# A decoder layer on eight cores: norm roots, RG-LRU tiles, SwiGLU banks, down projection and GELU restructured

## The chip, the cores and the metric

The kernel runs on all eight cores of one Trainium2 chip. Each core computes one of eight batch elements, with its own copy of the weights' reads and without talking to the others. The metric is the device time of the slowest core, in microseconds (us).

## What is computed

For each core, x is [2048, 1024] and p is [2048, 256]. All matmul operands are bf16 on the chip; the weights lie in HBM as float32 and are converted while they are loaded.

```python
h = rms_norm(x, g_mix);  z = h @ w_in + b_in        # 512 (S5) + 1024 (RG-LRU) + 2 x 1024 (gates)
y_a = s5_mixer(z_a)          # diagonal complex scan; z = gelu(y); z * sigmoid(z @ w_glu + b_glu)
y_b = rglru_mixer(z_b)       # causal conv of 4, r and i gates, a = exp(c*r), h = a*h + sqrt(1-a^2)*i*x
x = x + (sigmoid(g_a) * (y_a @ w_a_out) + sigmoid(g_b) * (y_b @ w_b_out)) @ w_o
h2 = rms_norm(x, g_ffn)
x = x + (silu(h2 @ w_ffn_gate) * (h2 @ w_ffn_up)) @ w_ffn_down        # hidden 2816
gate = sigmoid(rms_norm(x, g_ple_gate) @ w_ple_gate + b_ple_gate)
x = x + gate * rms_norm(p @ w_ple, g_ple)
return rms_norm(x, g_final)
```

## The kernel before

The 2048 rows are worked in four blocks (b = 0 to 3) of 512. The program is written by hand for each engine. `order()` (L40) makes one list of steps (kind, block, i, j), and every engine walks through this list and does its own part of each step, so the list is the order of work on every queue: PE (TensorE), ACT (ScalarE), DVE (VectorE), POOL (GpSimd) and SP. Semaphores join them. While block b goes through merge, FFN and embedding, the scan of block b+1 is woven in: `at` holds extra steps by slot and `beside()` puts them behind a step. Block 0's scan has nothing to run beside.

The kinds of steps that the change and the prediction touch:

- `xl`, `xs`, `xt`: load a 128-row tile of x, its RMS norm, and its transpose to `hm`. `ns`, `nt`: the same for the residual `x_res`, twice a block. `pe`/`pa`: the embedding p @ w_ple and its norm. `px`, `pf`: gate and final norm, then the store.
- Each norm is a Square with accumulation on ACT (L802, L872, L893, L911), a Sqrt on ACT, a reciprocal on DVE and one scaling pass on DVE.
- `ub`, `lc`, `ri`, `ld`, `le`: RG-LRU, one tile of 128 channels at a time, eight tiles: projection, convolution (L1077 to L1083), gates (tanh, then two Exp at L836 and L837), min and sqrt (L841), scan (L1100) and POOL's cast to bf16 (L578). `lru_buf` borrows four buffers from the other `hm`.
- `ua`, `bi`, `sxm`, `sxa` to `sxd`, `sym`, `sya`, `syb`, `syc`, `bo`, `glm`, `gle`: S5 in two halves. `bi` and `bo` rearrange rows by way of DRAM (`u_rows`, `z_rows`). GELU is a Square (L845), a pass, a Tanh (L849) and a pass.
- `mg`: for each of 8 column tiles, gate a, y_a product, gate b, y_b product (28 matmuls), two tanh on ACT, three passes on DVE. `wo`: output projection, two banks a tile.
- `ffm`, `ffe`: one of 22 chunks of the FFN: 16 matmuls into a gate bank and an up bank; Silu on ACT out of the gate bank, product on DVE (L1205). `dnm`, `dne`: down projection, four row tiles in four banks, all of a half in step.
- PSUM has eight banks: `bank_table` gives the S5 two, the rest of the scan a ring of two, and everything else a ring of four.
- Weights come as slabs of 512 KB (bf16) into nine slots, issued by POOL (L524) at the step whose matmul frees the slot; a slab cannot be issued before the slab nine places earlier is used up.

ScalarE holds one set of function tables at a time; the build puts an ACT_TABLE_LOAD before a function that the loaded set lacks.

## Time and profile before

| | before |
|---|---|
| median of 3 runs | 1536.05 us (1535.62 to 1538.97) |
| profiled execution, slowest core | span 1537.6 us (cores: 1518.8 to 1537.6) |
| PE busy | 1097.2 us, 71% (5440 matmuls) |
| DVE busy | 711.1 us, 46% (1154) |
| ACT busy | 657.1 us, 43% (938), of which the two largest groups of table loads 92.4 and 37.2 us |
| POOL busy | 224.0 us, 15% (337) |
| mean granted clock of TensorE | 0.852 of 2.4 GHz |
| slab loads (software queue) | 132.24 MB, 53.2% of the 16 DMA engines' span |
| moved in all | 174.41 MB, mean 113 GB/s |

The page shows one execution on its slowest core. Busy times of PE overlap the pipeline's drains. "Granted clock" is the share of 2.4 GHz that TensorE was allowed; a share of 0.5 is 1.2 GHz. The DMA share is the mean busy share of 16 engines and can read a little over 1.

### The profile page before, as it was taken

To read this page: it belongs to the slowest core of one execution; us is meant where nothing else is said; L and a number is where in the kernel's file an instruction comes from. 1 tells how busy PE (TensorE), PEld (TensorE's weight loads), DVE (VectorE), ACT (ScalarE), POOL (GpSimd) and SP (SyncE) were. 2 spreads that over 40 slices of the span, in tenths; PEclk is the share of its full clock that TensorE was granted. 3 is DMA by queue.
4 is the path that set the end of the run, shared out by engine and by line. 5 is a ranking of instruction groups with operands and counts; after the bars stand their busy time and mean duration, and the time that the engine had idled before them with its cause. 6 is when DMAs were issued, how large, how long until landed. Compare 5 with 4: busy or idle time off the path is not lost.

```text
span 1537.6 us, 17632 instructions; the slowest of 8 cores (1518.8 to 1537.6 us)
## 1 busy us (share of the span) xinstructions
PE 1097.2 (71%) x5440; PEld 486.3 (32%) x5440; DVE 711.1 (46%) x1154; ACT 657.1 (43%) x938; POOL 224.0 (15%) x337
## 2 busy tenths in 40 slices
PE   0321534876995896988487987997587959789965
PEld 0100312332442342433233432443233423344431
DVE  4485383326755235755344325664363045232125
ACT  2421542525555447226366346145365064131036
POOL 2047001110121110110111101121011101111100
PEclk9655755997897998987799998997799979999977
DMA  9400302995655794995547784977465819999831
GB/s 180 92 14 1 61 14 51 188 161 95 96 87 93 145 167 88 205 172 97 92 81 138 137 152 89 216 133 132 68 108 87 142 24 180 193 158 152 127 64 55
DMA packets 87579, 174.41 MB, mean 113 GB/s; under 512 B 41088, under 2 KB 45248, under 8 KB 87488
## 3 DMA queue, kind: packets, MB, share of 16 engines
q0 software_dynamic: 38672, 132.24, 53.2%
q1 hardware_dynamic: 48816, 41.04, 9.5%
q8 instruction: 47, 0.77, 0.2%
q14 instruction: 44, 0.36, 0.1%
HBM read 292.88 MB, written 12.58 MB: 199 GB/s over the span
## 4 chain that ended last, share of the span: by engine, by line
PE 45%; DVE 14%; ACT 13%; issue 12%; DMA 10%; POOL 3%; SPq 2%; DVEq 1%; ACTq 0%; POOLq 0%
PE ps L611 27%; PE ps L734 10%; DMA slot<-wall 4%; ACT L765 2%; PE ps L714 2%; DMA dtab<-s5d 2%; DMA w<-u_rows 2%; ACT xnf L872 1%; PE ps L685 1%; ACT L836 1%; ACT ftmp L765 1%; PE ps L756 1%; DVE hm L1100 1%; DVE lcx L1083 1%; DVE ftmp L1237 1%
## 5 line engine op out<-in xcount | busy, mean ns | idle before, releaser
L611 PE MATMUL ps<-h,slot 128*128 128x512 bf16 x1408 | 345.0, 406 | 62.4 <-ACT ftmp L765 56.2
L524 POOL DMA_DIRECT2D slot<-wall x260 | 138.2, 534 | 1023.1 <-PE ps L611 696.7
L611 PE MATMUL ps<-hm,slot 128*128 128x512 bf16 x896 | 234.4, 413 | 67.5 <-ACT hm L765 42.6
L611 PEld LDWEIGHTS ps<-h,slot 128*128 128x128 bf16 x1408 | 142.8, 103 | 260.2 <-issue 121.5
L1205 DVE TENSOR_TENSOR hid<-ftmp,ps 128x512 bf16<-128x512 f32 x88 | 60.4, 686 | 254.0 <-ACT ftmp L765 174.0
L734 PE MATMUL ps<-slot,hid 128*128 128x512 bf16 x704 | 154.1, 379 | 0.0
L611 PEld LDWEIGHTS ps<-hm,slot 128*128 128x128 bf16 x896 | 91.6, 104 | 191.9 <-issue 105.6
L765 ACT ACT_TABLE_LOAD x72 | 92.4, 1283 | 77.3 <-POOL A L578 45.5
L765 ACT ACTIVATE ftmp<-ps 128x512 f32<-128x512 f32 x120 | 69.5, 596 | 79.5 <-PE ps L611 77.5
L765 ACT ACTIVATE ftmp<-ps,hcol 128x512 f32<-128x512 f32 x64 | 43.1, 687 | 120.5 <-PE ps L611 120.4
L734 PEld LDWEIGHTS ps<-slot,hid 128*128 128x128 bf16 x704 | 68.5, 98 | 81.4 <-issue 0.5
L1180 DVE SCALAR_TENSOR_TENSOR ftmp<-ftmp,ps 128x512 f32<-128x512 f32 x64 | 43.4, 686 | 101.7 <-PE ps L611 91.7
L872 ACT ACTIVATE xnf<-x_res 128x1024 bf16<-128x1024 f32 x32 | 33.7, 1054 | 109.3 <-PE ps L734 78.1
L765 ACT ACTIVATE hm<-ps,hcol 128x512 f32<-128x512 f32 x64 | 40.6, 686 | 92.9 <-PE ps L638 86.3
L1083 DVE SCALAR_TENSOR_TENSOR lcx<-a2r,colp_sb,lcx 128x512 f32<-128x512 bf16 (+1 forms) x96 | 74.9, 780 | 10.4
L714 PE MATMUL ps<-slot,hid 128*128 128x512 bf16 x256 | 61.0, 393 | 18.1 <-DMA slot<-wall 10.3
L638 PE MATMUL ps<-lcx,wr_sb 128*128 128x512 bf16 x32 | 14.3, 448 | 82.0 <-DVE lcx L1083 82.0
L1210 DVE TENSOR_TENSOR x_res<-x_res,ps 128x512 f32<-128x512 f32 x32 | 20.9, 683 | 112.0 <-PE ps L734 112.0
L756 PE MATMUL ps<-slot,h 128*128 128x512 bf16 x256 | 72.5, 435 | 0.0
L841 ACT ACT_TABLE_LOAD x29 | 37.2, 1283 | 75.4 <-DVE hm L1092 75.3
L618 PE MATMUL ps<-ident_bf,xnf 128*128 128x128 bf16 x256 | 24.8, 257 | 57.1 <-DVE xnf L1201 57.1
L611 PE MATMUL ps<-w,w_glu_sb 128*128 128x512 bf16 x64 | 22.5, 519 | 57.0 <-DMA w<-z_rows 57.0
(168 smaller groups left out, 1420.0 us busy)
## 6 DMA issues: line engine op xcount, KB each, us to landing
slot<-wall POOLq DMA_DIRECT2D x220, 512.0 KB, 7.2
slot<-wall POOLq DMA_DIRECT2D x32, 384.0 KB, 13.9
stmp<-x SPq DMA_DIRECT2D x16, 512.0 KB, 9.3
x_res<-x SPq DMA_DIRECT2D x16, 512.0 KB, 23.3
...
```

The lines of the kernel that those rows point to most:

```text
L524: e.dma_start(out=slots[n % NSLOT][:, 0:size], in_=src[:, 0:size]).then_inc(dslab[n % NSLOT], 16)
L611: mm = e.matmul(bank, lhsT=w[:, c0 + k * step:c0 + k * step + 128], rhs=rhs(k), start=(k == 0), stop=(k == kt - 1))
L618: mm = e.transpose(out=bank[:, k * 128:(k + 1) * 128], in_=src[:, k * 128:(k + 1) * 128], identity=ident_bf[:])
L714: mm = e.matmul(bank, lhsT=blk(hid, k)[:, i * 128:(i + 1) * 128], rhs=w[:, (k % 4) * 512:(k % 4 + 1) * 512], start=(k == 0), stop=(k == 7))
L734: mm = e.matmul(bank, lhsT=blk(hid, k)[:, tt * 128:(tt + 1) * 128], rhs=w[:, (k % 4) * 512:(k % 4 + 1) * 512], start=(k == 0), stop=(k == 21))
L756: e.matmul(bank, lhsT=blk(h2, k)[:, i * 128:(i + 1) * 128], rhs=w[:, (k % 4) * 512:(k % 4 + 1) * 512], start=(k == 0), stop=False)
L765: e.activation(out=out, in_=in_, func=func, **kw).then_inc(drained[at[group][0]], 1)
L841: e.activation(out=lru_buf(b, 3), in_=lru_buf(b, 3), func=AF.Sqrt, bias=one_col, scale=1.0).then_inc(lru_a, 1)
L872: e.activation(out=xnf[:, (j % 2) * D:(j % 2 + 1) * D], in_=xr_tile(j), func=AF.Square, accum_out=stat[:, w:w + 1]).then_inc(ns_a, 1)
L1083: e.scalar_tensor_tensor(out=acc if k < 3 else xcb[i % 2], in0=ub[:, k:k + TB], scalar=col(C_CONVW + 8 * k + i), in1=acc, op0=ALU.mult, op ...
L1180: e.scalar_tensor_tensor(out=t, in0=t, scalar=1.0, in1=bank_of((name, b, i)), op0=ALU.add, op1=ALU.mult).then_inc(drained[at[(name, b, i)] ...
L1205: e.tensor_tensor(out=blk(hid, i), in0=F(i % 4), in1=bank_of(("fu", b, i)), op=ALU.mult).then_inc(drained[at[("fu", b, i)][0]], 1)
```

## The change

The diff renames much; its core is this.

1. **Roots.** Sqrt on ACT and the reciprocal on DVE go. New steps `xq`, `nq`, `pq`, `fq` do the Square on ACT, and POOL computes (mean + eps) to the power -0.5 in two instructions. Three memsets of the statistics go.
2. **RG-LRU in pairs.** `ri` only does the two tanh. A new step `lg` does two tiles at once, function by function. `ld`'s first pass is now `lt`; its min/negate pass is a ReLU on ACT. `le` works on a pair. `lru_buf` takes two more buffers in `ftmp`.
3. **Banks.** The FFN has six banks (three chunks) and the scan's ring moves to banks 0 and 1 during it. `wo`, `e` and `pg` are groups of two banks, emptied by one 1024-wide instruction each. The tanh of `pg` is written back into its banks.
4. **FFN start.** The first three chunks are done in two halves of 256 columns (`ffh`), the first as soon as two of four transposes are there.
5. **Down projection.** `dnm` does the first 12 of 22 row blocks for all four tiles, `dnt` the last 10 tile by tile, so the tiles end one after another.
6. **GELU** is one ACT instruction (Gelu_apprx_tanh); its result is half of what stood there, and the scales behind it change with it.
7. **Order.** The scan's steps lie at other slots; `glm` and `gle` move from the FFN into the down projection; the last `px` and `pf` of a block are done in the next block's first `mg`; `x_res` is loaded at the fourth `mg`. Weight slabs are laid out in pairs of tiles (64 slabs a block, 66 before, the same bytes) and POOL issues each two steps later in the list.

```diff
-                elif kind == "xs":
...
-                    e.activation(out=rcol[:, i:i + 1], in_=stat[:, i:i + 1], func=AF.Sqrt, bias=eps_col, scale=1.0 / D).then_inc(xs_a, 1)
+            def root(ready, c):
+                e.wait_ge(*ready)
+                e.tensor_scalar(out=rcol[:, c:c + 1], in0=stat[:, c:c + 1], scalar1=1.0 / D, scalar2=EPS, op0=ALU.mult, op1=ALU.add).then_inc(root_p, 1)
+                e.wait_ge(root_p, 2 * roots[steps[n]] + 1)
+                e.tensor_tensor(out=rcol[:, c:c + 1], in0=rcol[:, c:c + 1], in1=half_col, op=ALU.pow).then_inc(root_p, 1)
...
+                elif kind == "lg":
...
+                    for m in tiles:
+                        e.wait_ge(*drain_of(("r", b, m)))
+                        e.activation(out=lru_buf(b, m, 2), in_=lru_buf(b, m, 0), func=AF.Exp, bias=dcol[:, 8 + m:9 + m], scale=dcol[:, 8 + m:9 + m]).then_inc(lru_a, 1)
+                    for k, m in enumerate(tiles):
+                        e.activation(out=lru_buf(b, m, 2), in_=lru_buf(b, m, 2), func=AF.Relu, bias=one_col, scale=-1.0).then_inc(lru_a, 1)
+                    for m in tiles:
+                        e.activation(out=lru_buf(b, m, 0), in_=lru_buf(b, m, 0), func=AF.Exp, bias=dcol[:, m:m + 1], scale=dcol[:, m:m + 1]).then_inc(lru_a, 1)
+                    for k, m in enumerate(tiles):
+                        e.activation(out=lru_buf(b, m, 2), in_=lru_buf(b, m, 2), func=AF.Sqrt).then_inc(lru_a, 1)
...
-                    e.activation(out=w, in_=y, func=AF.Square).then_inc(gsq_a, 1)
-                    e.activation(out=w, in_=w, func=AF.Tanh, scale=GELU_C * GELU_K).then_inc(gth_a, 1)
+                    e.activation(out=u_groups(i), in_=v3(S(2 * (i % 2))), func=AF.Gelu_apprx_tanh).then_inc(gout_a, 1)
...
+        if kind in ("fg", "fu"):
+            return 2 + (2 * g[2]) % 6 + (kind == "fu"), 1
...
-        issue_at.setdefault(dn_steps[end - 1] if isinstance(end, int) else step_of[end], []).append(n)
+        issue_at.setdefault((dn_steps[end - 1] if isinstance(end, int) else step_of[end]) + 2, []).append(n)
...
+            plan(n, (("D4", (("glm", 0),)), ("D5", (("gle", 0), ("glm", 1), ("gle", 1))), ("D6", (("gle", 2), ("gle", 3)))))
```

The order of a scan beside blocks 1 and 2 (slots M: `mg`, W: `wo`, F: FFN chunk, D: down projection):

```diff
+            plan(n, (("M1", (("sxm", 0),)), ("M2", (("sxa", 0), ("ub", 0))), ("M3", (("sxb", 0), ("ub", 1))), ("M4", (("sxc", 0), ("lc", 0))), ("M5", (("sxd", 0), ("lc", 1))),
+                     ("M6", (("sym", 0), ("sya", 0), ("sya", 1), ("syb", 0), ("syb", 1))), ("M7", (("ub", 2), ("ub", 3), ("ri", 0), ("bo", 0))),
+                     ("W0", (("ri", 1), ("lg", 0))), ("W1", (("lt", 0), ("lt", 1))), ("W3", (("le", 0),)),
+                     ("F3", (("lc", 2),)), ("F4", (("lc", 3),)), ("F5", (("ri", 2), ("ub", 4))), ("F6", (("ri", 3), ("lt", 2), ("lt", 3))),
+                     ("F7", (("lg", 1), ("ub", 5), ("lc", 4))), ("F8", (("lc", 5),)), ("F9", (("le", 1), ("ub", 6))),
...
```

## Rows read from the trace of the kernel before

**Rows 1.** Windows by stage: us, each engine's busy us, PEclk, DMA share, GB/s

```profile
0.00:262.60 262.60, 74.84 (x609) 36.10 (x610) 146.41 (x231) 90.69 (x120) 65.30 (x52) 0.65 0.30 57
262.60:336.70 74.10, 64.06 (x305) 28.88 (x303) 24.38 (x39) 32.68 (x45) 10.09 (x19) 0.95 0.90 171
336.70:397.90 61.20, 40.12 (x239) 18.29 (x239) 41.27 (x75) 26.98 (x37) 4.86 (x9) 0.80 0.57 102
397.90:523.20 125.30, 99.28 (x452) 43.39 (x451) 66.04 (x112) 72.04 (x89) 19.02 (x31) 0.86 0.60 101
523.20:613.20 90.00, 75.88 (x361) 33.34 (x360) 33.38 (x52) 46.41 (x81) 11.08 (x21) 0.92 0.74 134
613.20:680.60 67.40, 62.39 (x353) 28.59 (x354) 45.72 (x84) 17.81 (x27) 11.15 (x19) 0.92 1.04 192
680.60:736.20 55.60, 44.54 (x223) 20.89 (x224) 29.27 (x48) 28.25 (x39) 5.93 (x10) 0.82 0.63 114
736.20:859.80 123.60, 87.20 (x356) 35.84 (x355) 53.61 (x89) 68.91 (x84) 15.83 (x28) 0.88 0.56 98
859.80:950.60 90.80, 76.44 (x361) 33.10 (x359) 33.34 (x52) 46.15 (x81) 11.07 (x21) 0.92 0.74 127
...
1278.30:1334.50 56.20, 50.52 (x225) 22.14 (x226) 22.39 (x32) 15.09 (x22) 7.98 (x16) 0.97 1.03 199
1334.50:1372.80 38.30, 30.69 (x144) 13.84 (x145) 12.34 (x18) 14.03 (x21) 3.62 (x7) 0.87 0.97 163
1372.80:1438.40 65.60, 65.60 (x305) 29.75 (x304) 13.07 (x19) 11.36 (x19) 10.03 (x19) 1.00 0.93 149
1438.40:1537.60 99.20, 68.73 (x297) 29.34 (x295) 33.52 (x49) 37.33 (x65) 5.28 (x10) 0.83 0.37 74
```

The busy times stand in the order PE, PEld (weight load), DVE, ACT, POOL.

**Rows 2.** Waits of the whole span: who waited for whom, us, times, longest

```profile
DVE hid L1205 <- ACT ftmp L765: 174.0, 39, 23.8
...
POOL slot L524 <- PE ps L747: 101.8, 3, 40.7
...
PE ps L611 <- DMA w<-z_rows: 57.0, 4, 15.7
```

**Rows 3.** Timeline of ACT in block 0's FFN: start, us, what

```profile
397.94 1.27 ACT L765 ACTIVATE hm<-ps,hcol 128x512 f32<-128x512 f32 x2 [2.49 <-PE ps L638]
399.23 1.28 ACT L836 ACT_TABLE_LOAD   x1
400.53 0.82 ACT L836 ACTIVATE hm<-hm,dcol 128x512 f32<-128x512 f32 x1
...
402.07 1.28 ACT L765 ACT_TABLE_LOAD   x1
403.36 0.60 ACT L765 ACTIVATE ftmp<-ps 128x512 f32<-128x512 f32 x1
```

**Rows 4.** Timeline of PE: one FFN chunk; first and last of an S5 output half

```profile
397.90 3.62 PE L611 MATMUL ps<-h,slot 128*128 128x512 bf16 x16
...
712.70 0.26 PE L682 MATMUL ps<-w,s_near 128*128 128x64 bf16 x1
...
718.69 0.29 PE L685 MATMUL ps<-s_bf,s_out 64*128 64x64 bf16 x2
```

**Rows 5.** Costliest groups of DVE: busy us, mean ns, idle before

```profile
L1083 DVE SCALAR_TENSOR_TENSOR lcx<-a2r,colp_sb,lcx 128x512 f32<-128x512 bf16 (+1 forms) x96 | 74.9, 780 | 10.4
L1205 DVE TENSOR_TENSOR hid<-ftmp,ps 128x512 bf16<-128x512 f32 x88 | 60.4, 686 | 254.0 <-ACT ftmp L765 174.0 <-PE ps L611 79.7
...
L1100 DVE TENSOR_TENSOR_SCAN hm<-hm,carry_lru 128x512 f32<-128x512 f32 x32 | 43.0, 1343 | 3.4
```

**Rows 6.** Chain that ended last, in order of time: start, us, what

```profile
1291.03 21.98 DMA slot<-wall
```

**Rows 7.** Groups of POOL by form: busy us, mean ns, idle before

```profile
L587 POOL TENSOR_TENSOR stmp<-w,dtab 128x512 f32<-128x512 bf16 x16 | 17.1, 1066 | 22.5 <-DVE s_bf L1155 15.0 <-DVE w L1170 7.3
...
L571 POOL MEMSET m8T<- 128x16 f32 x1 | 0.1, 125 | 0.1
```

More of the change, by code:

```diff
@@ L169, in order @@
-        add("pf", b, 3)
+            beside(f"F{c}")
+        for h in range(2):
+            for e in range(3):
+                add("dnm", b, h, e)
+                if h == 0 and e == 0:
+                    add("ffe", b, 21)
+                beside(f"D{7 * h + e}")
+            for tt in range(4):
+                add("dnt", b, h, tt)
+                add("dne", b, h, tt)
+                if h == 0:
+                    beside(f"D{3 + tt}")
+                elif tt == 0:
+                    add("nq", b, 1, 0)
+                    beside("D10")
+                elif tt == 1:
+                    add("nq", b, 1, 1)
+                    add("pe", b, 0)
+                    add("pq", b, 0)
+                    add("ns", b, 1, 0)
+                    beside("D11")
+                elif tt == 2:
+                    add("nq", b, 1, 2)
+                    add("ns", b, 1, 1)
+                    beside("D12")
+                else:
+                    add("nq", b, 1, 3)
@@ L215, in bank_table @@
-            had[bank] += 1
+            first, n = place(g)
+            last = first + n - 1
+            waits = []
+            for bank in range(first, first + n):
+                if user[bank] is not None and user[bank] not in waits:
+                    waits.append(user[bank])
+                user[bank] = (last, had[last] + 1)
+            at[g] = (first, n, last, had[last], waits)
+            had[last] += 1
     return at
@@ L284, in build_nc @@
             step_of[grp] = n
-    dn_steps = [n for n, (kind, _, _, j) in enumerate(steps) if kind == "dnm" and j < 5]
-    for b in range(NB):
-        for h in range(2):
-            for tt in range(4):
-                step_of[("dn", b, h, tt)] = steps.index(("dnm", b, h, 5))
+    for n, (kind, b, h, j) in enumerate(steps):
+        if kind == "ffh" and h == 1:
+            for c in range(3):
+                step_of[("fu", b, c)] = n
+        elif kind == "dnt":
+            step_of[("dn", b, h, j)] = n
+    dn_steps = [n for n, (kind, _, _, _) in enumerate(steps) if kind == "dnm"]
+    roots = {step: n for n, step in enumerate(step for step in steps if step[0] in ROOTS)}
     issue_at = {}
@@ L637, in pe @@
                         bank = bank_for((name, b, i))
[L638 removed]
+                        e.matmul(bank, lhsT=w[:, i * 128:(i + 1) * 128], rhs=xcb[i % 2], start=True, stop=True).then_inc(full((name, b, i)), 1)
                 elif kind == "k5":
```

704 lines of the change are left out of this document (333 added, 371 removed), and 21 rows, old and new, of tables (at, out, s).

## The prediction

> **What bounds the kernel now.** I read the profile in this order: the windows by stage, the waits, then the timeline inside one stage, then the groups that price an instruction. "Stages" are cut where TensorE starts a new kind of step. M is the eight `mg` steps; W runs from the first `wo` to the fourth FFN chunk; F is the other 19 chunks; T is the down projection and the gated embedding. The windows [rows 1] give 262.6 us for the prologue (block 0's scan, hidden behind nothing), then M, W, F, T of 74.1, 61.2, 125.3, 90.0 in block 0; 67.4, 55.6, 123.6, 90.8 in block 1; 327.7 for block 2 (950.6 to 1278.3; its stages start at 1018.2, 1067.4 and 1190.7, so they last 67.6, 49.2, 123.3 and 87.6); 56.2, 38.3, 65.6, 99.2 in block 3. The sum is 1537.6, the profiled span, 1.6 above the median of 1536.05.
>
> The reader should compare F of block 3 with F of block 1 [rows 1]. Without another block's scan beside it, F is 65.6 us long, all of it matmul. With a scan it is 123.6, of which PE is busy 87.2, and ScalarE only 68.9. So neither engine is full: they wait for each other. The waits show it [rows 2]: VectorE waits 174.0 us for the SwiGLU eviction of ScalarE, PE waits 57.0 us in four places for the S5 rows on their way through DRAM. The timeline shows why the eviction is late [rows 3]: around each pair of exponentials ScalarE reloads its table, 1.28 us each time, two loads for the exps alone. The next thing to see is the last wait of [rows 2]: the weight queue waits up to 40.7 us for the small matmuls of the embedding, because its slots are occupied all through T. M then begins with few weights, and there the 16 DMA engines are full: share 1.02 to 1.04 at 192 to 199 GB/s [rows 1], slabs need up to 22 us [rows 6].
>
> **The change part by part.** Prices: a matmul of 512 columns is 0.216 us (16 with their tail in 3.62) at 2.4 GHz [rows 4]; an S5 output half takes 6.3 us, 712.7 to 719.0 [rows 4]. ScalarE: tanh 0.64, exp 0.81, eviction 0.60, load 1.28 [rows 3]. VectorE: 0.69 for 512 columns, scan 1.34, conv step 0.78 [rows 5]. A 1024-wide pass is priced as two of 512 less a start: 1.3 on VectorE, 1.2 on ScalarE.
>
> *RG-LRU in pairs.* Before, one tile costs ScalarE 1.3 (tanh) + 1.6 (exp) + 0.7 (sqrt) + four loads 5.1 = 8.7, so 17.4 for two. After, a pair costs 2.6 + 3.2 + 1.4 (two ReLU, new) + 1.2 + three loads 3.9 = 12.3. VectorE loses one 0.48 pass per tile. The price is one unbroken stretch of `lg`: 3.2 + 1.4 + 1.2 + two loads 2.6 = 8.4, with the way back 9.7, in which no SwiGLU bank is emptied. Before, four banks gave two chunks of cover; now six banks give three. Three chunks are 10.4 us, so the stretch is just covered where no other work of ScalarE comes with it.
>
> *GELU as one function.* It removes a square and a tanh on ScalarE and two passes on VectorE (about 1.3 and 1.5 us per group, 16 groups). The `glu` matmuls go from F to the down projection; the last gelu ends about 3 us after chunk 21 starts, `glm` comes 18 us after it, and the DRAM round trip takes about 10 to 14 us, so the 57 us wait goes. If that cover fails it costs 5 us a block.
>
> *F.* PE work for blocks 1 and 2: 65.6 + four `ub` 6.9 + six `ri` 2.6 + one S5 half 0.6 + 6.3 = 82. VectorE has in it six convolutions at 3.5 (21), three `le` at 4.3 (13), 19 products at 0.75 (14), six `lt` (4.5), one S5 half 12 and 1.4: 66, in order. Laid out by hand from chunk 7 on, PE waits 1 us at chunks 15 and 16, 1.5 at 17, 1 at 18 and 5 before the S5 outputs, whose state is behind `lg` and `sxc`: F = 92. Block 0 has both S5 halves there, 7 us of matmul and another 5 of waiting, less what overlaps: 102. Block 3: 65.6.
>
> *W.* The first 3.5 us matmuls, 1.8 for `ri`, then `lg` 8.4 stands before the first square: 13.7. Square 1.2, root 1.0, scale 1.3, two `lt` 1.5, then three passes at 1.3: about 22.5. A square and an eviction, 2.2, then the first half chunks start, partly at 1.2 GHz, 7; two transposes with evictions 2.5; second halves 5.2; hand-overs 1.5. Together 41 for blocks 0 to 2. In block 3 no `lg` stands there: wo 14, norm chain 5, transposes and evictions 4, half chunks 5.2: 28.5.
>
> *Roots on GpSimd.* Sqrt with its load, and the reciprocal, become two [128,1] instructions there. The trace has no `pow`. Bounds from its rows: 0.1 us each (a memset of 16 columns, 0.125) to 1.07 (512 columns of a product) [rows 7], so 0.2 to 2.1 a root; I take 1.0 with both hand-overs, nearer the short row because only one column is moved.
>
> *T.* 176 matmuls 38.0, four transposes 1.8, `glm` 3.5: 43.3. The embedding: per tile 18 + 4 matmuls, 4.8; four of them 19, `ua` 6.9, transposes 1.8, about 5 of waits for norms and tanh: 33. Before, loads and norms made each tile 9 to 10 us. T = 76.5 for blocks 0 and 1, 68.5 for block 2 (no `xt`, no `ua`). Block 3: 38.2, first product after 8, then four rounds of two passes 2.5, square 1.2, root 1.0, final pass 1.3 with hand-overs, 6.6 each, 3.5 for the last store: 38; T = 76.
>
> *M.* PE work in blocks 1 and 2: 48.4 + `ub` 6.9 + `ri` 0.4 + S5 6.9 = 62.6. But the weights: three slabs are there, the rest follow when the last embedding matmuls free their slots, some 5 us before M and at M. By M's end 19 slabs of 0.52 MB and 9 loads or stores of 0.52 MB must move, 14.7 MB; at 192 GB/s 76 us, less the 5: 71, and 3 for a gap while GpSimd does a root before it issues. M = 74, which is **longer** than now. The change also moves the last tile's final norm, its store and the loads of `x_res` into M, and lets GpSimd issue each weight two steps later in its list; both stand in front of the same slabs, and the store and loads are in the nine. Block 3: 15 slabs and 8 others, 12.1 MB, 62 at 195 GB/s, near 65. Block 0, prefetched: 73.
>
> The Trainium skill's page "HBM Reference" (Specifications) gives some 358 GB/s per core with both cores of a pair streaming. A slab is read as float32, twice the bytes it writes, so 14.7 MB written are 24.6 read: 69 us by an estimate from that page, where the row's rate gives 76. Whoever takes it gets M of 67, and 20 us less in all.
>
> *Prologue.* The chain through GpSimd's table setup starts 5 us later, since a pair's two tiles stand before it, ScalarE's pairs save some 3 us a tile behind it, and the GELU chain 5: 252 against 262.6, with an uncertainty of 12 either way.
>
> **Sum.** 252 + (73 + 41 + 102 + 76.5) + (74 + 41 + 92 + 76.5) + (74 + 41 + 92 + 68.5) + (65 + 28.5 + 65.6 + 76) = 252 + 292.5 + 283.5 + 275.5 + 235.1 = 1338.6 in the profile, 1.6 less in the median, and 3 put on for hand-overs not listed: **1340 us**, 12.8% faster.
>
> **Rivals.** (a) *The scan still jams F.* Any step that ScalarE does beside `lg` outlasts the three chunks, and VectorE stands in order behind it. F then keeps most of its waits, 112 in blocks 1 and 2 and 118 in block 0, and W 49: 56 + 24 on top, 1420. For it: 66 us of VectorE in 82 of PE; against: both engines are under 85%. (b) *The weights come sooner*, M is bound by PE at 64 and block 3's by 54, and F keeps 88: 41 less, 1299. For it: slabs landing late in M of the old kernel hardly hold PE up, which is busy 62.4 of 67.4 us [rows 1]. (c) *Slower: the root on GpSimd.* There are 20 roots per block, half of them on the path, in GpSimd's queue ahead of weight issues. Each us over my 1.0 costs 40 us; from 6 us a root on the kernel is slower than before, and at 6.3 it takes 1552. For it: no row shows a `pow`; against: every small instruction there is under 1.1 us [rows 7]. (d) *The table loads don't go*: if squares, ReLU or GELU each bring a load of their own, 60 to 80 loads stay and sit in `lg`: F 104, T 82, giving 1395.
>
> A rule speaks for (c): "GPSIMD Engine Reference" of the Trainium skill, 2.1, says that the first call to a freshly loaded kernel pays a code load of about 6 us that no instruction shows. If `pow` and the descriptor work displaced each other, every root would pay it, and that page's figure would give (c)'s 1540. No instruction of this trace shows such a gap.
>
> **How the numbers follow.** Forecast 0.64, (a) 0.16, (b) 0.08, (c) 0.04, (d) 0.05, something that leaves the time within 0.2% 0.01, other causes of slower 0.02. The forecast's own spread is 1305 to 1385: prologue 12, roots at their bounds -15 to +40, M and F 5 each a block. The range 1295 to 1415 leaves out the far part of (a) and (c). Faster by over 0.2% (about what a measurement of this kernel can tell from no change): 0.93; within 0.2%: 0.01; slower: 0.06.
>
> **What would show it.** Right: F of block 1 near 92 with VectorE no longer waiting 174 us for the eviction; no wait for `z_rows`; about 65 table loads; the longest waits of PE at the start of M, for slabs; T near 76. Wrong: a root longer than 2 us; a `z_rows` wait at `glm`; M under 67; F over 100 in blocks 1 and 2; a prologue not under 262.

## The result and the profile after

The changed kernel takes 1464.0 us (median of 4 runs, 1461.98 to 1476.35); the kernel before took 1536.05 beside it (median of 3). The ratio is 0.953 (95% interval 0.949 to 0.957): 4.7% faster, where 12.8% was forecast. 1464 lies outside the range of 1295 to 1415. The profiled execution after spans 1460.5 us (cores: 1439.2 to 1460.5), and the stages of the forecast (1338.6) miss it by 122 us. In some executions one die runs at a lower clock than the other; all medians below leave such runs out, and where a profile shows it I read a core of the other die.

Windows of the profile after, cut by the same rule as [rows 1] (us; PE, PEld, DVE, ACT, POOL busy; granted clock; DMA share; GB/s):

```profile
0.00:250.50 250.50, 69.09 (x608) 35.29 (x609) 139.50 (x207) 80.34 (x112) 69.44 (x60) 0.67 0.36 66
250.50:327.00 76.50, 65.35 (x323) 29.92 (x322) 29.33 (x43) 26.27 (x39) 13.60 (x26) 0.98 0.83 160
327.00:369.30 42.30, 31.22 (x195) 18.89 (x196) 16.02 (x18) 20.23 (x28) 8.95 (x16) 0.88 0.45 83
369.30:488.70 119.40, 95.68 (x511) 43.45 (x509) 68.75 (x129) 53.35 (x74) 21.30 (x31) 0.86 0.65 106
488.70:581.90 93.20, 78.41 (x377) 34.29 (x375) 32.03 (x31) 33.52 (x51) 21.80 (x45) 0.93 0.68 119
581.90:670.10 88.20, 70.21 (x338) 30.32 (x338) 42.64 (x67) 19.49 (x30) 14.66 (x27) 0.85 0.95 183
670.10:710.70 40.60, 29.50 (x195) 18.50 (x196) 16.03 (x18) 20.91 (x29) 8.95 (x16) 0.92 0.60 106
710.70:809.40 98.70, 85.45 (x430) 38.62 (x428) 56.41 (x104) 48.21 (x68) 19.13 (x29) 0.93 0.69 117
809.40:906.30 96.90, 79.51 (x377) 34.44 (x375) 32.50 (x32) 34.48 (x53) 22.33 (x45) 0.91 0.65 120
...
1206.90:1275.70 68.80, 52.47 (x226) 22.08 (x226) 21.19 (x28) 13.98 (x21) 11.53 (x22) 0.90 0.93 181
...
1376.20:1460.50 84.30, 64.04 (x297) 27.60 (x295) 30.95 (x29) 20.71 (x32) 17.01 (x34) 0.90 0.42 87
```

Put beside the forecast (us, block by block; a stage begins with PE's first matmul of it):

| | prologue | M | W | F | T |
|---|---|---|---|---|---|
| before | 262.6 | 74.1, 67.4, 67.6, 56.2 | 61.2, 55.6, 49.2, 38.3 | 125.3, 123.6, 123.3, 65.6 | 90.0, 90.8, 87.6, 99.2 |
| forecast | 252 | 73, 74, 74, 65 | 41, 41, 41, 28.5 | 102, 92, 92, 65.6 | 76.5, 76.5, 68.5, 76 |
| after | 250.5 | 76.5, 88.2, 84.6, 68.8 | 42.3, 40.6, 40.6, 34.9 | 119.4, 98.7, 99.6, 65.6 | 93.2, 96.9, 75.8, 84.3 |
| after less forecast | -1.5 | +32.1 | +6.9 | +31.7 | +52.7 |

The reader should see three things. W and F became 100 us shorter together (45.9 and 54.5). M took 53 us of it back, more than the 21 that the forecast charged. T of blocks 0 and 1 is 3 and 6 us longer than before; some 3.5 us of that are the `glm` matmuls, which now stand in it.

Waits of the profile after (who waited for whom, us, times, longest) that answer to [rows 2]:

```profile
DVE hid L1254 <- ACT ftmp L855: 104.5, 23, 9.6
...
PE ps L759 <- DVE s_bf L1219: 51.4, 6, 12.6
...
PE ps L688 <- DMA slot<-wall: 44.1, 12, 10.6
...
PE ps L688 <- DMA w<-z_rows: 25.8, 4, 12.5
```

The 174.0 us of VectorE behind ScalarE are 104.5, and table loads are 58 instead of 157. But PE now waits 44.1 us in the merge for weight slabs (3.7 before), and 6.8 more at the end of block 0's merge for a slab of the output projection. The wait for `z_rows` is not gone either. It is 25.8 instead of 57.0, 12.5 of it in the prologue and 8.0 at `glm` in block 1.

Timeline of PE at the start of M in block 1 (start, us, what, idle before it):

```profile
581.94 1.89 PE L688 MATMUL ps<-hm,slot 128*128 128x512 bf16 x8 [0.50 <-DVE ftmp L1274]
592.37 1.87 PE L688 MATMUL ps<-w,slot 128*128 128x512 bf16 x4 [8.55 <-DMA slot<-wall]
596.01 3.57 PE L688 MATMUL ps<-hm,slot 128*128 128x512 bf16 x8 [1.77 <-DMA slot<-wall]
600.11 1.89 PE L688 MATMUL ps<-A,slot 128*128 128x512 bf16 x8 [0.53 <-DMA slot<-wall]
```

```profile
581.90:602.00 20.10, 9.22 (x29) 3.10 (x30) 6.84 (x6) 4.09 (x7) 3.45 (x9) 0.66 1.02 200
```

One merge tile, three waits for slabs, 20.1 us where 6.2 are work at the full clock. The waits are 10.9; some 3 more go because the same matmuls, after the long wait, take 9.2 us at a mean granted clock of 0.66. The same happens at tile 4 (14.3 us), where the next group of slabs begins. In block 3 tile 4 alone lasts 23.8.

And the place where F lost most. First ScalarE, then VectorE, then PE, timelines of the profile after in block 1:

```profile
777.54 0.62 ACT L855 ACTIVATE ftmp<-ps 128x512 f32<-128x512 f32 x1
778.18 1.28 ACT L925 ACT_TABLE_LOAD   x1
779.48 0.81 ACT L925 ACTIVATE hm<-hm,dcol 128x512 f32<-128x512 f32 x1
...
783.65 1.28 ACT L933 ACT_TABLE_LOAD   x1
784.95 0.63 ACT L933 ACTIVATE hm<-hm 128x512 f32<-128x512 f32 x1
785.48 0.61 ACT L933 ACTIVATE ftmp<-ftmp 128x512 f32<-128x512 f32 x1
786.11 1.28 ACT L855 ACT_TABLE_LOAD   x1
787.41 1.08 ACT L855 ACTIVATE ftmp<-ps 128x512 f32<-128x512 f32 x2
```

```profile
788.18 0.69 DVE L1254 TENSOR_TENSOR hid<-ftmp,ps 128x512 bf16<-128x512 f32 x1 [4.49 <-ACT ftmp L855]
788.78 0.20 DVE L1216 COPY s_bf<-s_bf 128x16 bf16<-128x16 bf16 x1
789.08 0.69 DVE L1218 TENSOR_TENSOR s_bf<-stmp 128x512 bf16<-128x512 f32 x1
789.69 0.69 DVE L1219 TENSOR_TENSOR s_bf<-stmp 128x512 bf16<-128x512 f32 x1
```

```profile
790.73 0.21 PE L759 MATMUL ps<-w,s_near 128*128 128x64 bf16 x1 [7.25 <-DVE s_bf L1219]
```

The stretch of `lg` is 9.2 us from load to load (9.7 was reckoned). The banks cover it for PE's chunks: from 776.41 to 783.48 PE runs chunks without a wait. But `sxd` stands on VectorE behind the product of a chunk, that product behind the stretch, and `sym` on PE behind `sxd`. So PE meets the stretch after all, by way of VectorE's order.

### The profile page after: what moved, and what is told of

The parts are those of the page before. It is cut to its first block, busy times and chain, and to the rows that moved or that the text cites. A ratio compares the mean times of both kernels' runs of the same rounds, so it can differ in the third digit from the quotient of the medians.

```text
span 1460.5 us, 17548 instructions; the slowest of 8 cores (1439.2 to 1460.5 us)
## 1 busy us (share of the span) xinstructions
PE 1071.3 (73%) x5632; PEld 499.2 (34%) x5632; DVE 655.3 (45%) x951; ACT 505.2 (35%) x727; POOL 304.8 (21%) x489
## 3 DMA queue, kind: packets, MB, share of 16 engines
q1 hardware_dynamic: 48816, 41.04, 10.3%
## 4 chain that ended last, share of the span: by engine, by line
PE 46%; DMA 15%; DVE 14%; issue 12%; ACT 10%; POOL 2%; SPq 1%; DVEq 0%; ACTq 0%; POOLq 0%
PE ps L688 25%; DMA slot<-wall 7%; PE ps L846 4%; PE ps L789 3%; PE ps L801 3%; PE ps L826 3%; DMA stmp<-x 2%; PE ps L816 2%; DMA z_rows<-w 2%; DVE lcx L1144 2%; DMA dtab<-s5d 2%; PE ps L762 2%; PE ps L759 1%; SPq L541 1%; DVE x_res L1006 1%
## 5 line engine op out<-in xcount | busy, mean ns | idle before, releaser
L688 PE MATMUL ps<-h,slot 128*128 128x512 bf16 x1216 | 278.3, 389 | 0.2 <-ACT ftmp L855 0.2
L688 PEld LDWEIGHTS ps<-h,slot 128*128 128x128 bf16 x1216 | 120.9, 100 | 149.4 <-issue 14.6
L1254 DVE TENSOR_TENSOR hid<-ftmp,ps 128x512 bf16<-128x512 f32 x88 | 59.9, 684 | 197.7 <-ACT ftmp L855 104.5
L1234 DVE SCALAR_TENSOR_TENSOR hid<-hid,ps 128x512 f32<-128x512 f32 x64 | 43.3, 685 | 143.2 <-PE ps L688 143.2
L855 ACT ACTIVATE hid<-ps,hcol 128x512 f32<-128x512 f32 x64 | 43.8, 686 | 171.7 <-PE ps L688 171.7
L855 ACT ACTIVATE ftmp<-ps 128x512 f32<-128x512 f32 x88 | 51.3, 597 | 123.8 <-PE ps L688 114.3
L597 POOL TENSOR_SCALAR rcol<-stat 128x1 f32<-128x1 f32 x80 | 21.8, 272 | 342.1 <-ACT xnf L960 127.7
L816 PE MATMUL ps<-slot,hid 128*128 128x512 bf16 x384 | 84.5, 379 | 0.0
L1144 DVE SCALAR_TENSOR_TENSOR lcx<-a2r,colp_sb,lcx 128x512 f32<-128x512 bf16 (+1 forms) x96 | 77.5, 808 | 10.3
L826 PE MATMUL ps<-slot,hid 128*128 128x512 bf16 x320 | 74.5, 387 | 0.0
L688 PE MATMUL ps<-A,slot 128*128 128x512 bf16 x256 | 64.9, 399 | 11.9 <-DMA slot<-wall 11.8
L789 PE MATMUL ps<-slot,hid 128*128 128x512 bf16 x256 | 66.9, 425 | 9.1 <-DMA slot<-wall 6.8
L759 PE MATMUL ps<-w,s_near 128*128 128x64 bf16 x128 | 29.3, 229 | 51.4 <-DVE s_bf L1219 51.4
L855 ACT ACTIVATE hm<-ps,hcol 128x512 f32<-128x512 f32 x48 | 31.6, 686 | 89.5 <-PE ps L715 59.7
L801 PE MATMUL ps<-h,slot 128*128 128x256 bf16 x384 | 44.9, 279 | 20.5 <-ACT h L855 20.5
## 6 DMA issues: line engine op xcount, KB each, us to landing
slot<-wall POOLq DMA_DIRECT2D x244, 512.0 KB, 10.3
```

The costliest lines, as they stand in the source:

```text
L688: mm = e.matmul(bank, lhsT=w[:, c0 + k * step:c0 + k * step + 128], rhs=rhs(k), start=(k == 0), stop=(k == kt - 1))
L759: e.matmul(dst, lhsT=s5_near[:, grp * 128:(grp + 1) * 128], rhs=U[:, grp * NCH:(grp + 1) * NCH], start=True, stop=False)
L789: mm = e.matmul(bank[:, hf * 512:(hf + 1) * 512], lhsT=blk(hid, k)[:, i * 128:(i + 1) * 128], rhs=w[:, (k % 4) * 512:(k % 4 + 1) * 512], s ...
L801: mm = e.matmul(bank[:, i * 256:(i + 1) * 256], lhsT=w[:, q * 1024 + k * 128:q * 1024 + (k + 1) * 128], rhs=blk(h2, k)[:, i * 256:(i + 1) ...
L816: mm = e.matmul(bank, lhsT=blk(hid, k)[:, tt * 128:(tt + 1) * 128], rhs=w[:, (k % 4) * 512:(k % 4 + 1) * 512], start=(k == 0), stop=False)
L826: mm = e.matmul(bank, lhsT=blk(hid, k)[:, j * 128:(j + 1) * 128], rhs=w[:, (k % 4) * 512:(k % 4 + 1) * 512], start=False, stop=(k == 21))
```

## The experiments

Each kernel ran beside the kernel before on the same chip. The chips differ: the kernel before took 1536 to 1542 us on them, so medians of different runs compare to some 6 us only, and the ratio to the kernel before is the better measure where one is given. Medians of few runs have wide intervals, so I read the stages of the profile first; each profile is of one execution, and that of `x_first` took 1441 us. Stages of those that matter (us, as in the table above):

| | prologue | M | W | F | T | median |
|---|---|---|---|---|---|---|
| after | 250.5 | 76.5, 88.2, 84.6, 68.8 | 42.3, 40.6, 40.6, 34.9 | 119.4, 98.7, 99.6, 65.6 | 93.2, 96.9, 75.8, 84.3 | 1464 |
| layout | 250.1 | 67.8, 77.9, 77.8, 59.8 | 45.4, 45.8, 40.7, 37.2 | 119.6, 99.1, 99.4, 65.4 | 94.2, 90.7, 78.7, 84.4 | 1438 |
| half_bytes | 252.1 | 75.0, 74.3, 73.2, 58.1 | 43.4, 41.7, 40.5, 34.9 | 119.8, 99.4, 99.6, 65.6 | 97.9, 95.5, 78.9, 84.5 | 1435 |
| glm_late | 251.8 | 74.9, 88.3, 87.8, 67.7 | 42.0, 40.7, 40.8, 35.1 | 119.0, 98.5, 99.4, 65.4 | 89.9, 93.5, 73.4, 84.3 | 1456 |
| sym_glm_late | 252.3 | 75.6, 91.9, 83.5, 70.2 | 43.6, 41.6, 40.6, 33.2 | 112.9, 90.6, 92.5, 65.6 | 94.3, 90.3, 73.5, 83.9 | 1437 |
| x_first | 252.5 | 74.6, 91.5, 84.4, 67.5 | 42.4, 40.9, 40.8, 35.1 | 112.3, 91.7, 92.3, 65.4 | 96.7, 93.7, 73.5, 84.4 | 1430 |
| all_moves2 | 250.8 | 67.9, 74.1, 72.7, 60.2 | 41.8, 46.9, 49.2, 33.2 | 109.7, 92.3, 92.2, 65.6 | 96.0, 90.1, 73.9, 83.8 | 1404 |
| half_bytes2 | 250.2 | 67.9, 71.9, 71.1, 55.5 | 48.0, 40.8, 40.7, 33.2 | 110.4, 92.1, 89.8, 65.6 | 91.2, 93.2, 76.5, 84.4 | 1385 |
| half_down | 249.7 | 75.9, 87.1, 84.4, 68.3 | 42.6, 40.6, 40.6, 34.8 | 112.6, 89.5, 92.5, 65.6 | 81.0, 82.2, 73.5, 84.1 | 1413 |
| resident | 246.9 | 67.9, 71.7, 69.9, 58.4 | 43.5, 46.1, 44.9, 35.5 | 110.6, 92.5, 92.5, 65.6 | 81.9, 93.1, 76.6, 87.9 | 1391 |

**M: the order of need, or the bytes.** `layout` gives each merge tile its two slabs again:

```diff
-            if i % 2 == 0:
-                add(("ga", b, i // 2), E_GA + i // 2, 2048, ("ga", b, i + 1))
...
+            add(("mgg", b, i), E_MG + 2 * i, 2048, ("gb", b, i))
+            add(("mgp", b, i), E_MG + 2 * i + 1, 1536, ("pb", b, i))
```

> The changed kernel with the merge weights laid out as before: each column tile has its own two slabs (gates a and b; y_a and y_b products), so tile 0 needs two slabs instead of four, and the bytes stay the same. Theory A (order of need): in the changed kernel tile 0 of block 1 lasts 20.1 us and tile 4 14.3, each because four slabs of a new group must be there. With two slabs a tile, tile 0 takes about 10 and tile 4 about 6.5 to 8; M is 76 in block 1 (88.2 now), 73 in block 2 (84.6), 62 in block 3 (68.8), and the whole 1435. Theory B (bytes): some 16 MB must move in M at 200 GB/s however they are ordered; the waits only spread over the tiles, M stays at 88, 85 and 69 within 3, and the whole within 5 of 1464.

Measured 1438 (two runs, 1435.8 and 1440.4). M is 8.7, 10.3, 6.8 and 9.0 shorter, and the wait at tile 4 is gone (6.2 us in block 1). Tile 0 of block 1 still lasts 19.2: its second slab is issued only when the embedding's first slots come free, and lands 13 us later. In block 1 half of the gain goes back in W (45.8, from 40.6), where VectorE waits 19.3 us for `x_res`. So the order of need is a cause, worth some 25 us (two runs, so roughly), and something else is behind it.

`half_bytes` keeps the layout in pairs of tiles and loads half of each merge slab:

```diff
-                add(("gb", b, i // 2), E_GB + i // 2, 2048, ("gb", b, i + 1))
+                add(("gb", b, i // 2), E_GB + i // 2, 1024 if b else 2048, ("gb", b, i + 1))
```

> The changed kernel, but the weight slabs of the merge load only their first 1024 of 2048 columns in blocks 1 to 3 (the rest of each slab holds older data, so the merge's results are wrong there): 3.7 MB less in each M, same slots, same issues, same order. Theory B (bytes on the 16 DMA engines): M falls by most of 3.7 MB at 200 GB/s, 18 us: 70 in block 1, 67 in block 2, 53 to 56 in block 3, the whole 1410 to 1418. Theory C (slots and issue: the slabs come late because the slots are freed and issued late, each with its own latency): tile 0 still waits 8 us or more, M 78 in block 1, the whole about 1440.

Measured 1435, between the two. M is 13.9, 11.4 and 10.7 shorter, not 18: tile 0 still takes 15.7 us in block 1 with half the bytes. Bytes and slots each hold a part.

`issue_at_once` puts the issue of a slab back to the step that frees its slot:

```diff
-        issue_at.setdefault((dn_steps[end - 1] if isinstance(end, int) else step_of[end]) + 2, []).append(n)
+        issue_at.setdefault((dn_steps[end - 1] if isinstance(end, int) else step_of[end]) + 0, []).append(n)
```

> The changed kernel, but GpSimd issues each slab at the step that frees its slot, as before the change, not two steps later. My step: the delay and the root ahead of it cost 3 us in each M. If so M is 85 in block 1 and 82 in block 2, and the whole 1455. Rival: at once means that GpSimd waits for the matmul that frees the slot while squares for its roots are ready; the roots come later, W and T grow by 2 to 4 us each: 1475 to 1490.

Measured 1463.5, M 87.5 and 81.3 in blocks 1 and 2, T 90.6 and 93.4, F of block 0 125.9. Neither: M is 3.3 shorter in block 2, as the theory has it, but only 0.7 in block 1 and 0.3 in block 3. T of blocks 0 and 1 is 2.6 and 3.5 shorter and F of block 0 is 6.5 longer, so the whole gains nothing. My 3 us for a gap on GpSimd show in one M of three.

**T: glm, then what stood behind it.** `glm_late` moves the glu matmuls three places:

```diff
-            plan(n, (("D4", (("glm", 0),)), ("D5", (("gle", 0), ("glm", 1), ("gle", 1))), ("D6", (("gle", 2), ("gle", 3)))))
+            plan(n, (("D7", (("glm", 0),)), ("D8", (("gle", 0), ("glm", 1), ("gle", 1))), ("D9", (("gle", 2), ("gle", 3)))))
```

> The changed kernel, with the glu matmuls three places later in the down projection (glm 0 behind the fourth tile of the first half rather than behind the second; glm 1, the evictions and products move with it). Theory: PE waits at glm 0 for the rows on their way through DRAM (8.0 us in block 1, 3.6 in block 0, 1.7 in block 2, with a slow clock for some us behind the first two); these go, and T is 87 in block 1 (96.9), 88 in block 0 (93.2), 74 in block 2 (75.8), the whole 1447. Rival: the norms of the next x tiles, whose loads stand behind the same rows in SP's queue, are late in any case, and PE waits for them instead (xt 3 waits 3.5 us already): T falls by under 3, the whole stays over 1458.

Measured 1456, T 3.3 and 3.4 shorter in blocks 0 and 1. Both numbers lie between theory and rival, and the rival's mechanism is what the trace shows: the wait at `glm` is gone, and PE waits 8.5 us at `xt` 0.

`sym_glm_late` also moves the last S5 output two chunks back (`("F18", (("sxd", 1), ("sym", 1)))` becomes `("F18", (("sxd", 1),))`, with `sym` 1 in F20):

> The same as the run before, and the output matmuls of the second S5 half two chunks later (slot F20 instead of F18; the additions and GELUs behind F21). Theory: VectorE forms the S5 state behind the product of chunk 16, which waits for ScalarE's 8.7 us stretch of lg; PE stands 7.3 us before these matmuls and runs its next chunk at a slow clock. Two chunks later the state is there: F 90 in block 1 (98.7), 91 in block 2 (99.6), 110 in block 0 (119.4). The rows reach DRAM some 6 us later, which glm at its later place still covers. The whole: 27 less than glm_late, about 1420. Rival: F is bound by VectorE's queue as a whole and the same wait comes at the next step (sya, or the first down projection, which waits for the products): F unchanged within 3 us.

Measured 1437, 19 less than `glm_late`, where 27 were expected. F is 90.6, 92.5 and 112.9, so 6 to 8 us are gained in each block, as the theory has it, but T of block 0 grew by 4 and M of block 1 by 3.6. PE at `xt` 0 now:

```profile
830.61 1.01 PE L695 MATMUL ps<-ident_bf,lcx 128*128 128x128 bf16 x8 [8.70 <-DVE lcx L1128]
```

`x_first` lets SP issue the x tiles ahead of the S5 rows:

```diff
-            plan(b + 2, (("D0", (("xl", 0), ("xl", 1))), ("D4",
+            plan(b + 2, (("F21", (("xl", 0), ("xl", 1))), ("D4",
```

> As sym_glm_late, and SP issues the first two x tiles of the next front (xl 0, xl 1) behind chunk 21, ahead of the S5 rows (bo 1), where they stood behind them. In sym_glm_late the wait at glm had gone and PE waited 8.8 us (block 0) and 8.7 us (block 1) at xt 0 instead. Theory (SP's order): the x loads stand behind bo, which waits for its own stores to land; ahead of it they land in time: T 82 in block 1 (90.3), 85 in block 0 (94.3), 73.5 in block 2, the whole 18 less, 1419. Rival (transfers): two loads of 512 KB ahead delay the rows by 5 us or more, and the wait comes back at glm: T within 3 us of 90 and 94, the whole over 1430.

Measured 1430 (1429 to 1441), with T 96.7 and 93.7, no shorter. Beside the kernel before, it is no faster than `sym_glm_late` either (ratios 0.933 and 0.932). The rival again; the wait is back at `glm`. Timeline of PE in block 1, then SP's own queue:

```profile
822.15 3.62 PE L816 MATMUL ps<-slot,hid 128*128 128x512 bf16 x16
837.46 3.57 PE L688 MATMUL ps<-w,w_glu_sb 128*128 128x512 bf16 x8 [11.69 <-DMA w<-z_rows]
```

```profile
806.51 1.08 SPq L524 DMA_DIRECT2D stmp<-x  x2
807.76 12.99 SPq L541 DMA_DIRECT2D z_rows<-w  x8
824.27 0.38 SPq L544 DMA_DIRECT2D w<-z_rows  x1
```

From the first x tile to the issue of the load back are 17.8 us, and the DMA view of this stretch gives 12.9 us for that load of 256 KB to land. Moving one transfer ahead of another only chose which of them PE waits for.

`glu_in_gate` moves `glm` to the start of the gate stage (with `gate_tmp` as the buffer of its tanh):

```diff
+            at["GL"] = [("glm", n, 0, 0), ("gle", n, 0, 0), ("gle", n, 1, 0)]
+            at["GE"] = [("glm", n, 1, 0), ("gle", n, 2, 0), ("gle", n, 3, 0)]
...
+            if (kind, i) == ("nt", 0):
+                beside("GL")
```

> As x_first, and the glu matmuls move out of the down projection into the start of the gate stage: glm 0 with its two evictions ahead of the first transpose nt 0, glm 1 ahead of pg 0 (their tanh goes to a buffer in hid, which is free by then). In x_first PE waited 12.8 and 11.7 us at glm 0, because the S5 rows need 16 us to DRAM and 13 back while slabs and x tiles share the 16 engines. Theory: the trip takes 30 us wherever it stands; glm 0 is now 29 us behind the end of F, so no wait is left, and glm fills the 3 to 6 us in which PE waits there for the norm: T 80 in block 1 (93.7), 83 in block 0 (96.7), 72 in block 2; the whole 1405. Rival: evictions and products of glu stand in the norm's chain on ScalarE and VectorE and cost there what the wait cost: over 1425.

Measured 1435, T 90.1, 95.3, 78.1. Neither as written: 9.7 us of wait stand at `xt` 2 in block 1, whose x tile is loaded behind the rows, and 4 more at `glm`. In four runs the same wait has now stood at `glm`, at `xt` 0, at `glm` again and at `xt` 2.

`half_down` asks what it is made of. It is `x_first` with the down projection's slabs halved:

```diff
-            add(("dn", b, i, j), E_DN + 6 * i + j, 2048, dn_used)
+            add(("dn", b, i, j), E_DN + 6 * i + j, 1024, dn_used)
```

> x_first, but the slabs of the down projection load only half of their columns (its results are wrong): 2.9 MB less in each T. In x_first PE waits 12.8 and 11.7 us at glm 0 in blocks 0 and 1 for the S5 rows, whose stores took 13 us to land behind two x tiles and whose load took 13 again, among slabs. Theory (bytes): both legs fall to 7 us or less, the wait to under 3 us, T to 85 (93.7 and 96.7). Rival (the rows' own 8 stores of short lines and the two handshakes take that long anyway): the wait stays over 8 us.

T is 81.0 and 82.2. No wait at `glm` or `xt` is left. The issues of this stretch in `x_first` (800 to 850 us) and in `half_down` (775 to 830 us), KB each and median us to landing:

```profile
stmp<-x SPq DMA_DIRECT2D x4, 512.0 KB, 13.5
z_rows<-w SPq DMA_DIRECT2D x8, 32.0 KB, 11.3
...
w<-z_rows SPq DMA_DIRECT2D x1, 256.0 KB, 12.9
```

```profile
stmp<-x SPq DMA_DIRECT2D x4, 512.0 KB, 5.9
...
z_rows<-w SPq DMA_DIRECT2D x8, 32.0 KB, 5.5
w<-z_rows SPq DMA_DIRECT2D x1, 256.0 KB, 3.2
```

The same requests take a quarter to a half of the time once 256 KB less come with each slab. It is the bytes beside them, not their short lines or handshakes. This settles the cause in T, and its size: about 12 to 16 us a block.

**Everything together, and the bound behind M and W.** `all_moves` joins `layout` and `x_first`, gives block 0 the S5 places of the others, and moves one gain load:

> As x_first, with three moves more: the merge's weights laid out by tile as in the run layout; in block 0 the second S5 input product and its first pass two places earlier and the first S5 output one place later (the places that they have in blocks 1 and 2: in the changed kernel ri 6 waits 7.6 us there for a bank that sxa empties, and sym 0 waits 6.4); the reload of gA out of the start of M into the FFN of block 1. If the waits seen are the causes and add up: M 68, 78, 75, 60, W 42 to 46, F 100, 90, 92, 65.6, T 85, 82, 75, 84: 1380, 37 less than x_first. If they only trade places with one another (bytes above all), it stays over 1400.

Measured 1397 (1395 to 1412), under 1400 and 17 over the sum. In its profile (the run of 1412) M is 74.2 and 74.0 in blocks 1 and 2, as summed, but T is 96.0 and 94.0 in blocks 0 and 1 where 85 and 82 stood, and F of block 0 is 110.7, not 100. `all_moves2` adds `glu_in_gate` and the last norm ahead of the merge:

```diff
+            if i == 0 and b > 0:
+                add("fq", b - 1, 3)
+                add("pf", b - 1, 3)
             add("mg", b, i)
```

> All moves together: as all_moves, glm in the gate stage as in glu_in_gate, and the last tile's Square and final norm ahead of the first merge tile rather than behind it (in all_moves W was 52.0 in block 2 and 46.3 in block 1, where VectorE waits for x_res, whose load waits for the store of the last output tile, which stood behind a merge tile that waits for slabs). If these causes are right: prologue 250, b0 68, 43, 108, 82; b1 76, 42, 91, 79; b2 75, 42, 93, 72; b3 60, 35, 65.6, 84: 1366. If bytes are the bound of M whatever the order, M and W together stay at 120 in blocks 1 and 2: 1372 to 1380.

Measured 1404 (1402 to 1411): no gain over `all_moves`, 38 over the sum. T of blocks 0 and 1 (96.0 and 90.1) holds 25 of the 38, W of blocks 1 and 2 holds 12. M and W of block 1 are 121.0 together, of block 2 121.9. Before they were 123.0 and 116.8. The DMA view of `all_moves2` from 565 to 672 us (KB each, median us to landing) shows what is late now:

```profile
slot<-wall POOLq DMA_DIRECT2D x17, 512.0 KB, 21.3
...
out<-x_res SPq DMA_DIRECT2D x3, 512.0 KB, 47.3
gB<-gains SPq DMA_DIRECT2D x1, 512.0 KB, 46.5
```

An output tile needs 47.3 us to its store, and `x_res` can be loaded only behind it. VectorE then waits:

```profile
657.90 1.23 DVE L1250 SCALAR_TENSOR_TENSOR x_res<-ps,x_res 128x1024 f32<-128x1024 f32 x1 [20.81 <-DMA x_res<-x]
```

`half_bytes2` is `all_moves2` with the merge's slabs halved (`2048` to `1024 if b else 2048`, `1536` to `768 if b else 1536`):

> all_moves2, but the merge's weight slabs load only half of their columns in blocks 1 to 3 (the merge's results are wrong there): 3.7 MB less in each M. Theory (bytes): M and W together fall by most of 3.7 MB at 200 GB/s, 18 us, until PE's own work is the bound: M 65 in block 1 (74.1), W 41 (46.9), so 106 instead of 121; block 2 the same (121.9), block 3 M 55 (60.2); the whole 1365. Rival (SP's list: the loads of x_res stand behind two u_rows trips and the stores of the output, each with a wait for landing): slabs come sooner, but wo 2 still waits 8 us or more for x_res, M and W over 113, the whole over 1385.

Measured 1385. The wait for `x_res` is gone (W 40.8 and 40.7), and M and W are 112.7 and 111.8, 8 to 10 less, not 15: M still has 5 us at tile 0 and its own hand-overs. So bytes are a cause, and a smaller one than my theory's number.

`resident` keeps the gains in SBUF as bf16 and gives the embedding's input its own buffer:

```diff
-        gA = sb("gA", [128, D], F32)
...
+        gain = [sb(f"gain{q}", [128, D], BF16) for q in range(5)]
+        pT_sb = sb("pT_sb", [128, 1024], BF16)
```

> all_moves2 with less to move and more room: the five gain vectors stay in SBUF as bf16 (they were float32 and two of the three buffers were reloaded in every block, 512 KB each time, 1 MB a block and mostly in M), and the embedding's input has a buffer of its own in the room this frees, so that one slot more is free for the merge's weights at the end of T. If bytes and slots bound M and W: M 70 in blocks 1 and 2 (74), W 43 (47 to 49), the rest as it was: 1382 (1403). If neither does: 1400.

Measured 1391 (1387 to 1396): ratio to the kernel before 0.903 (0.899 to 0.907). It computes the whole layer. It is 5% faster than the changed kernel and the fastest complete one here. The gain over `all_moves2` lies midway between the two expectations. M and W of blocks 1 and 2 are 10 us shorter together, where 17 were expected; T of block 0 is 14 shorter, since its wait of 9.5 us for an x tile fell to 0.6, which nobody forecast, while in block 1 that wait is 9.2. Tile 0 of block 1 takes 6.6 us now (13.9 in `all_moves2`). PE waited 6.0 us there for the tile's second slab; now that slab's slot comes free with the down projection instead of with the embedding, and the wait is gone. Behind it PE waits 3.0 us for ScalarE's gate, which stands behind the Square that I moved ahead.

**The roots.** `roots_back` computes them as before, Sqrt on ScalarE and reciprocal on VectorE:

```diff
+            def root(sem_, n, c):
+                e.wait_ge(sem_, n)
+                e.activation(out=rcol[:, c:c + 1], in_=stat[:, c:c + 1], func=AF.Sqrt, bias=eps_col, scale=1.0 / D).then_inc(root_a, 1)
...
+                e.reciprocal(out=rcol[:, c:c + 1], in_=rcol[:, c:c + 1]).then_inc(rec_v, 1)
```

> The changed kernel, with the roots alone as before: Sqrt on ScalarE behind each Square (80 of them, each with a table load before and mostly one after), reciprocal on VectorE before the scaling pass; GpSimd computes none. Theory (my step: a root costs 1.04 us on GpSimd and is worth its place): each root costs about 2 us in the chain and 2.6 us of ScalarE, four or five loads a tile stand in the embedding, where a tile of PE work is 7.5 us: W 4 us more and T 10 more a block, the whole 1515. Rival: the roots were mostly off the path, or GpSimd's queue delayed slabs behind them as much as it saved: within 15 us of 1464.

Measured 1470.6 (1466 to 1478), 7 us over the changed kernel, with a ratio of 0.958 (0.954 to 0.961) against 0.953 (0.949 to 0.957), so not clear of the spread. ScalarE is busy 603.7 us instead of 505.2, with 117 table loads instead of 58. VectorE waits 99.0 us for these roots, no more than the 115 us that it waits for GpSimd's in the changed kernel. The rival's number; the run does not say which of its two reasons holds.

`roots_double` computes each power twice:

```diff
+                e.tensor_tensor(out=junk[:, 0:1], in0=rcol[:, c:c + 1], in1=half_col, op=ALU.pow).then_inc(junk_p, 1)
+                e.wait_ge(junk_p, roots[steps[n]] + 1)
                 e.tensor_tensor(out=rcol[:, c:c + 1], in0=rcol[:, c:c + 1], in1=half_col, op=ALU.pow).then_inc(root_p, 1)
```

> The changed kernel, with the power computed twice in a row for each root (one more [128,1] instruction of 0.55 us on GpSimd and its hand-over, about 0.7 us; the first result is thrown away). My prediction counted 40 of the 80 roots on the path, so 0.7 x 40 = 28 us: 1492. Rival: in the changed kernel only the roots of the norm before the FFN, of the norm before the gate and of the last two tiles are awaited, some 16 to 20: 12 us, 1476. Over 1500 would say that GpSimd's queue holds up the slabs.

Measured 1478.8 (1476 to 1486), 15 us more. At 0.7 us each that would be 21 of 80 roots on the path, half of what I counted. This is an estimate: by the ratios (0.965 and 0.953, each within 0.004) it is 18 us, give or take 9.

**GELU alone**, in the kernel before (y_a enters at half weight there):

```diff
-                    e.activation(out=w, in_=y, func=AF.Square).then_inc(gsq_a, 1)
+                    e.activation(out=u_groups(i), in_=v3(S(2 * (i % 2))), func=AF.Gelu_apprx_tanh).then_inc(gout_v, 1)
```

> The kernel before, with the GELU alone changed: one Gelu_apprx_tanh on ScalarE in place of square, pass, tanh, pass (its result is half of the old one and the scale of the shared product is left, so y_a enters at half weight). By my prices it saves 1.3 us of ScalarE and 1.5 of VectorE for each of 16 groups and two hand-overs: prologue 257 (262.6), F 120 in blocks 0 to 2, the wait for z_rows (57 us in all) 12 shorter: 1516. Rival: the function brings two table loads a pair of groups, 2.6 us in ScalarE's queue, and the gain in F and at z_rows is used up: 1530 or more.

Two runs, 1508.0 and 1519.4, so some 20 to 30 us less; my sum was 20. On core 3 F is 106.4 in block 1 and 108.1 in block 2, 15 to 17 less than before, the prologue 254.6, and the wait for `z_rows` 13.4 instead of 57.0: most of what the changed kernel gained in those places is the GELU's (it gained 24 to 25 in each of the two F). F of block 0 is 125.6, no shorter than before. Table loads rise from 157 to 169 and cost less than the passes they replace.

## Why the prediction was wrong, step by step

**Right: the bound, the prologue, W of blocks 0 to 2, the price of a root.** F was held by ScalarE and VectorE waiting for each other: its 123.6 us in block 1 became 98.7. The prologue is 250.5 (252 forecast), W 42.3, 40.6, 40.6 (41). W of block 3 is 34.9, not 28.5: the sum has one set of half chunks at 5.2, the trace has two, of 7.1 and 5.4. A root takes 1.04 us from the end of the Square's accumulation to the end of the power wherever nothing disturbs it (1.0 was taken). Table loads are 58 (about 65). The sign and the place of the loss were right too: M got longer, and PE waits for slabs at its start. Rivals (b), (c) and (d) did not happen: M of blocks 1 and 2 is over 84, table loads did go, and nothing of the 6 us a root that spoke for (c) shows in the trace (the first root took 1.07 us, the longest of 80 took 2.4). Of rival (a), F of block 0 did come (119.4, where it had 118); F of blocks 1 and 2 is under 100.

**Wrong: M, +32 us.** The step was "14.7 MB at 192 GB/s, less the 5, and 3 for a gap on GpSimd". M of block 1 moved 16.1 MB (183 GB/s over 88.2 us), since a u_rows trip and a gain load fall into it, and the gap shows in one block of three (`issue_at_once`). More weighty, a sum of bytes asks only when the last byte lands. The new layout makes tile 0 need four slabs and tile 4 four more, when the nine slots are mostly held by the embedding and two `ua` slabs. "Three slabs are there" did not ask which. When M of block 1 began (581.9), two slabs had landed, tile 0's first and one for the scan's `ub`, and a third on its way was for tile 4. Tile 0's other three were issued at 581.0, 581.6 and 585.5, as the embedding's slots came free, and landed 11 to 14 us later. `layout` gave 7 to 10 us a block for it; with half the merge's bytes (`half_bytes`) M was 11 to 14 shorter, so bytes hold a part too. I had read the layout as "the same bytes" and priced it at nothing.

The rule from the Trainium skill that I had weighed, "HBM Reference" (Specifications), would have made M 67. With the change no M of block 1 was under 71 in any run, half the merge's bytes included, so the measurement decides against that estimate; bytes were only one of the terms.

**Wrong: T, +53 us.** Two steps. "The DRAM round trip takes about 10 to 14 us": it takes 21 here from the last GELU (810.8) to the row's landing (832), and 30 in `x_first`, since slabs and x tiles run beside it. And the x tiles of the next front had no price at all, though SP issues them behind the rows. With T's bytes cut by `half_down` T is 81.0 and 82.2, 5 over the forecast. PE waits there for the norm chain three times (2.7, 1.2 and 1.0 us in block 1) and runs pg 0 at a lower clock (6.8 us instead of 4.4); the forecast had about 5 for such waits and nothing for the clock. T of block 3 missed by 8.3: its gate stage and tail last 45.3 us, where 38 were reckoned, with two waits of 3 us for the norm chain that my rounds of 6.6 did not hold.

**Wrong: F, +32 us.** "PE waits 5 before the S5 outputs" was 7.3 in block 1 and 5.7 in block 2, in block 1 with 2.2 more in the next chunk, which runs at a lower clock (0.62 of 2.4 GHz, a mean between both levels, where it was 1.00 some 20 us earlier):

```profile
796.90:802.70 5.80, 5.80 (x19) 2.23 (x18) 0.00 (x0) 0.60 (x1) 0.00 (x0) 0.62 0.00 0
771.00:780.00 9.00, 6.47 (x30) 2.71 (x29) 8.90 (x15) 5.20 (x8) 3.54 (x5) 1.00 0.34 57
```

The first window is chunk 19 behind the wait, the second lies before it. `sym_glm_late` returned 6 to 8 us a block. Block 0 missed by 17: `sym` twice (6.4 and 7.4), and `ri` 6 waited 7.6 for a bank, since the S5 input product had taken both banks of the scan's ring and VectorE emptied them behind a scan. I laid out block 1 and took block 0 as the same plus an overlap; its order is another one.

**Mis-sized, without harm here:** roots on the path (about 21 by estimate, not 40). What moving them was worth was never a term of its own in my sum; it is at most some 15 us, and 7 by the medians (`roots_back`). The range was too narrow because its spread took each term's own error and none for the resource that M and T share.

What stays open: M of blocks 1 and 2 is still 7 to 9 us over PE's 62.6 us of work in `resident` (71.7 and 69.9), where 3 of them are the wait for the gate; the other waits of PE in its trace are each 1.2 us or less, and no run takes them apart. T of block 1 still waits 9.2 us for an x tile in `resident`. Nor was it tried what pairs, banks and the two-part down projection give each alone.
